# Low parts of nineteen projection tiles: from VectorE to GpSimd

**Profile.** The page is one execution under the profiler, slowest core; times in us unless marked ns, Lnnn a source line. Parts: engine busy times, 40 slices in busy tenths (PEclk is TensorE's granted clock), DMA queues, the critical chain, the costliest instruction groups (busy, mean ns, idle before and its releaser), DMA issues.

```text
span 1612.8 us, 27293 instructions
## 1 busy us (share of the span) xinstructions
PE 1553.0 (96%) x10213; PEld 1257.3 (78%) x10214; DVE 1321.4 (82%) x1098; ACT 1069.4 (66%) x1011; POOL 315.3 (20%) x262
## 2 busy tenths in 40 slices
PE   5999999987989999999999999999999999999996
PEld 4677777775868888888888888888888888888885
DVE  5556656555499999999999999999999999999996
ACT  4635353434367877777777777777777777777774
POOL 6200000000145312211211222122222112212210
PEclk9999999997989999999999999999999999999998
DMA  6110101005399999999999999999999999999992
GB/s 191 50 54 27 54 28 44 12 2 200 136 363 388 363 389 382 385 382 380 379 376 372 384 390 375 376 368 375 376 377 384 387 375 372 376 362 384 381 377 112
DMA packets 98189, 463.21 MB, mean 287 GB/s; under 512 B 11136, under 2 KB 37792, under 8 KB 48848
## 3 DMA queue, kind: packets, MB, share of 16 engines
q1 hardware_dynamic: 86032, 429.59, 67.9%
q0 software_dynamic: 12096, 32.75, 7.7%
HBM read 448.51 MB, written 22.69 MB: 292 GB/s over the span
## 4 chain that ended last, share of the span: by engine, by line
PE 74%; DVE 1%; DMA 1%; issue 0%; ACT 0%; DVEq 0%; POOLq 0%
PE psum L1919 29%; PE psum L1922 14%; PE psum L1947 14%; PE psum L1952 7%; PE psum L1317 3%; PE psum L1901 2%; PE psum L1909 2%; PE psum L1935 1%; DVE w_pieces_lo L1741 0%; DMA xg<-h_rows,gath_i 0%; PE psum L2037 0%; PE psum L1333 0%; PE psum L1325 0%; DVE x L1863 0%; DMA w_pieces<-in_w_out 0%
## 5 line engine op out<-in xcount | busy, mean ns | idle before, releaser
L1741 DVE TENSOR_TENSOR w_pieces_lo<-w_pieces,w_pieces_hi 128x2048 fp32r<-128x2048 f32 x384 | 867.3, 2286 | 79.9 <-ACT w_pieces_hi L1605 79.8
L1605 ACT ACTIVATE w_pieces_hi<-w_pieces 128x2048 fp32r<-128x2048 f32 x384 | 736.2, 1919 | 220.7 <-PE psum L1922 156.7
L1919 PE MATMUL psum<-w_pieces_hi,xh 128*128 128x512 f32 x1024 | 284.5, 400 | 0.0
L1919 PE MATMUL psum<-w_pieces_hi,xl 128*128 128x512 f32 x1024 | 274.4, 390 | 0.0
L1922 PE MATMUL psum<-w_pieces_lo,xh 128*128 128x512 f32 x1024 | 274.2, 389 | 0.0
L1919 PEld LDWEIGHTS psum<-w_pieces_hi,xl 128*128 128x128 f32 x1024 | 192.3, 188 | 41.3
L1922 PEld LDWEIGHTS psum<-w_pieces_lo,xh 128*128 128x128 f32 x1024 | 192.2, 188 | 40.2
L1919 PEld LDWEIGHTS psum<-w_pieces_hi,xh 128*128 128x128 f32 x1024 | 185.5, 189 | 45.1 <-issue 11.3
L1545 POOL DMA_INDIRECT sum_rows<-ys,this_i x30 | 114.5, 3815 | 423.8 <-ACT ys L1625 423.5
L1947 PE MATMUL psum<-w_pieces_hi,ah 128*128 128x512 f32 x512 | 158.0, 390 | 0.1
L1947 PE MATMUL psum<-w_pieces_hi,al 128*128 128x512 f32 x512 | 157.7, 389 | 0.0
(11 more groups left out here) (369 smaller groups left out, 1915.1 us busy)
## 6 DMA issues: line engine op xcount, KB each, us to landing
w_pieces<-in_mlp_w SPq DMA_DIRECT2D x384, 1024.0 KB, 7.9
w_raw<-in_w_in SPq DMA_DIRECT2D x26, 512.0 KB, 4.0
w_pieces<-in_w_out SPq DMA_DIRECT2D x8, 512.0 KB, 9.1
sum_rows<-x POOLq DMA_DIRECT2D x5, 512.0 KB, 3.7
chunk_work<-in_x SPq DMA_DIRECT2D x4, 512.0 KB, 5.6
x<-in_x SPq DMA_DIRECT2D x4, 512.0 KB, 13.6
h_rows<-w_pieces POOLq DMA_DIRECT2D x4, 512.0 KB, 3.5
x<-sum_rows POOLq DMA_DIRECT2D x4, 512.0 KB, 11.5
```

The source lines that it names most:

```text
L1605: nc.scalar.activation(hi[:, p % RING], raw[:, raw_slot(b, p)].rearrange("p r n -> p (r n)"), ACT.Copy).then_inc(s_hi, 1)
L1741: nc.vector.tensor_tensor(lo[:, p % RING], raw[:, raw_slot(b, p)].rearrange("p r n -> p (r n)"), hi[:, p % RING].bitcast(F32), ALU.subtrac ...
L1919: nc.tensor.matmul(bank(up_bank(b) + c), a[:, k, :], hi[:, p % RING, c * 512:(c + 1) * 512], start=False, stop=False)
```

**Old kernel.**

| what | value |
|---|---|
| median of 3 runs | 1616.17 us (1615.53 to 1617.78) |
| profiled execution, its own time | 1614.44 us |
| its span | 1612.8 us |
| TensorE busy | 1553.0 us (96%) |
| VectorE busy | 1321.4 us (82%) |
| ScalarE busy | 1069.4 us (66%) |
| GpSimd busy | 315.3 us (20%) |
| mean granted TensorE clock | 0.988 |

**Computes.**

```python
h = rmsnorm(x, attn_norm_w[l])
p = h @ w_in[l]                       # 1024 x 3328: 26 tiles of 128 columns
q, k, v, p_rw = jnp.split(p, [DA_WIDTH, 2 * DA_WIDTH, 3 * DA_WIDTH], axis=-1)
...                                   # rotary embedding of q and k, lam
o_da = diff_attention(q, k, v, lam, lam_init, subln_w[l])
o_rw = rwkv7_group(p_rw, ...)         # recurrent mixing, 8 heads of 64
x = x + jnp.concatenate([o_da, o_rw], axis=-1) @ w_out[l]
h = rmsnorm(x, ffn_norm_w[l])
x = x + moe_ffn(h, ...)               # 32 experts, top 4
```

**Change tried.** The subtractions of tiles 7 to 25 are taken out of VectorE's list and stand, in the same order, at the end of GpSimd's. Those of tiles 0 to 6 stay. Semaphores, buffers and the other engines' lists are as they were.

```diff
@@ def _(pool):
         pool.wait_ge(s_emptied, 16)
+        for n in range(LEAD + 2, IN_TILES):
+            pool.wait_ge(s_whi, n + 1)
+            nc.gpsimd.tensor_tensor(w_lo[:, n % 3], w_raw[:, n % 2], w_hi[:, n % 3].bitcast(F32), ALU.subtract).then_inc(s_wlo, 1)
@@ def _(dve):
             nc.vector.tensor_tensor(khat[:], k_, pi_[:], ALU.mult).then_inc(DV.sem, DV.step("khat"))
-            split(n0 + 2)
...
             level_added(0)
-            if more:
-                split(n0 + 3)
...
             level_added(2)
-            if more:
-                split(n0 + 4)
...
             level_added(4)
-            if more:
-                split(n0 + 5)
             largest(3)
-            if more:
-                split(n0 + 6)
             weights(3)
...
-            if more:
-                split(n0 + 7)
             dve.wait_ge(PE.sem, PE.reached(j, "o_turn"))
```

**Effect.** The edit cost 0.6% of the run time.

The changed kernel takes 1625.97 us (median of 6 runs, 1621.89 to 1627.34), against 1616.04 us before (6 runs, 1614.67 to 1617.78): a ratio of 1.006 with a 95% interval from 1.0049 to 1.0071. It is 9.9 us slower. The profiled execution took 1625.71 us, its span is 1624.1 us, its mean granted clock 0.984.

A forecast was written before the change was run, and what follows sets the result against it. TensorE was taken to set the pace in the mixing stage, about 55 to 345 us, with most of VectorE's freed 23 us off the path. 1616.2 less 3 gave 1613.3 us, range 1609.0 to 1618.0.

The forecast's parts named there:

- I charge nothing for the sharing of memory: Mixing stage: GpSimd's subtractions beside VectorE add 0 us, since VectorE's subtractions between 20 and 55 us took no longer.
- The gain of 3 us: Subtractions among the levels no longer delay TensorE: 0.25 us plus about 0.75 us in each of three pairs.
- The estimate of 3.0 to 3.4 us: Length of each moved subtraction on GpSimd, from its 1.5 to 1.7 us for half as many elements.
- lateness of the low parts: Tile 7's low part, tightest place, four times: 3.4 us just fit in 3.89 us; all other low parts come earlier.
- The strongest way to the other side: GpSimd needs about 5 us per tile, third tiles 1.3 us late, VectorE slowed: about 1621 us; slower by over 0.2%: 0.16.

**Why the prediction was wrong.**

The prediction was 1613.3 us, with a range up to 1618.0; the kernel takes 1625.97 us. The main cause of the 9.9 us: while GpSimd runs one of its 2.4 us subtractions, a VectorE operation with two inputs in SBUF that starts after it waits until it is over. Three such waits cost 0.48 us each on the path, two cost 2.1 us each, and TensorE, which idled 2.2 us at each of the two, then ran for a while at the lower of its two clocks, 1.2 instead of 2.4 GHz, about 4.5 us in all by the timelines. With the low parts of tiles 7, 13, 19 and 25 alone, the third of each pair, made by VectorE again, the kernel took 1616.39 us, as before the change.

- "I charge nothing for the sharing of memory" is the step that failed: a term put at nothing, which measured 5.6 us of held operations on the path and about 4.5 us of half clock behind them. It rested on VectorE's own subtractions from 20 to 55 us, said to take no longer than later ones, by a mean of 1.23 us over 25. But only six of the 25 ran beside a busy GpSimd, and who waits depends on who started first. At 48.35 us GpSimd's two-input operation had started first and was almost over, and VectorE's subtraction took 1.45 us instead of 1.22. At 26.00 us VectorE had started first, and the trace of before shows who paid:

```profile
26.00 1.23 DVE L536 TENSOR_TENSOR w_lo_sb<-w_raw,w_hi_sb 128x1024 fp32r<-128x1024 f32 x1
```

```profile
26.28 2.08 POOL L357 TENSOR_TENSOR qr<-sc,qr 128x512 f32<-128x512 f32 x1
...
30.11 1.30 POOL L357 TENSOR_TENSOR qr<-sc,qr 128x512 f32<-128x512 f32 x1
```

  GpSimd's operation started 0.28 us after VectorE's and took 2.08 us, where the same operation took 1.30 us at 30.11 us. A mean over one engine's instructions hid it. The Trainium skill states the rule, in the page "SBUF — State Buffer", sections "SBUF: two separate sides" and "Who interferes with whom": a VectorE instruction with two SBUF inputs contends with a GpSimd instruction that reads SBUF, not with one that only writes it, and whoever starts first has the shared port for the whole instruction. For GpSimd's subtractions and memsets the traces agree: VectorE's product took 2.77 to 2.89 us for 0.69 us behind a subtraction and 0.69 us beside a memset, and masks with one input in PSUM kept their 0.41 us beside a subtraction. For a GpSimd operation with one input they agree only in part, and here the measurement decides. In the trace of before, a VectorE subtraction that started 0.88 us into such an operation of 1.50 us was not held:

```profile
45.46 1.50 POOL L356 TENSOR_SCALAR sc<-cosb 128x512 f32<-128x512 f32 x1
```

```profile
46.34 1.23 DVE L536 TENSOR_TENSOR w_lo_sb<-w_raw,w_hi_sb 128x1024 fp32r<-128x1024 f32 x1 [6.64 <-ACT w_hi_sb L375]
```

  One that started 0.21 us into another such operation of 1.49 us, in the changed kernel at 35.61 us, took 1.48 us. So the one-input operation held VectorE early in its length and no longer in its second half.

- The gain of 3 us, 0.25 and about 0.75 us in each of three pairs from subtractions removed among the levels, did not come. With fifteen of the nineteen subtractions off VectorE and nothing held on the path, the kernel took 1616.39 us against 1616.36 before the change. VectorE's idle time before a row maximum in the first pair was 0.39 us before the change (first row) and is 1.52 us behind it (second row): the 1.1 us that the subtraction had taken turned into a wait for TensorE. I had read TensorE's short waits as the price of the subtraction ahead of them; they are the return time of one engine's result to the other, and stand without it (3.0 us for the small statistics, before and after).

```profile
93.95 0.69 DVE L583 TENSOR_REDUCE ast<-psum 128x2 f32<-128x512 f32 x1 [0.39 <-PE psum L813]
```

```profile
94.72 0.69 DVE L586 TENSOR_REDUCE ast<-psum 128x2 f32<-128x512 f32 x1 [1.52 <-PE psum L805]
```

- The estimate of 3.0 to 3.4 us for GpSimd's subtraction was too high: it took 2.4 us. The rows it was scaled from, 1.5 to 1.7 us for half as many elements, are means with waits for VectorE in them; the same operations took 1.28 to 1.30 us where nothing held them. The Trainium skill, "GPSIMD Engine Reference", section "3. Performance versus the Vector engine", has GpSimd 1.96 times slower than VectorE at a `tensor_tensor` addition of float32; here the subtraction's medians, 2.39 us over 1.22 us, give the same ratio.

- That lateness of the low parts would cost nothing was right: no wait of TensorE for a low part is among the waits of the changed kernel, and the tightest, that of tile 13, was there 1.4 us ahead of its first product. Not all others came earlier, as was said: those of tiles 12, 18 and 24 were there 12.5 us ahead instead of 13.7, which costs nothing either.

- The strongest way to the other side named a slowed VectorE, but beside a GpSimd operation of 5 us, as an addition to lateness. The direction was there, with a chance of only 0.16. Not foreseen at all was how the loss builds up. Being 0.48 us late put VectorE 0.13 us behind GpSimd at the next meeting, where it is 0.34 us ahead in the kernels without that lateness; this turned an operation that costs nothing into one that costs 2.1 us and the clock. With only the subtractions of tiles 8, 14 and 20, the fourth of each pair, on GpSimd the kernel took 1616.10 us, and with only these three taken back 1617.28 us: each part of the change is all but free, and together they cost 9.9 us. With eleven spare matmuls put into TensorE's wait the changed kernel took 1622.61 us, 3.4 us less, at a granted clock of 1.00 in that stretch instead of 0.60.

Settled only in the profiled executions is the share of the clock. From the held product (`rkv<-khat,rkv`) to the level product behind it (`chunk_work<-chunk_work,psum`) the second and the third pair took 11.11 us before the change, 16.54 and 15.32 us in the changed kernel, and 13.95 us each with TensorE's wait filled: 2.57 us for the holds and 0.27 us for the added matmuls. What the changed kernel lost beyond the holds, 2.86 and 1.62 us, is the half clock. The medians give less: 3.4 us, and about 0.5 us more for the added matmuls. How often the clock fell in executions that were not profiled is open. One of the six of the changed kernel took only 1621.89 us, 5.9 us over before, at a mean granted clock of 0.988 as before the change; that would fit the holds without the half clock, but there is no trace of it.

The two profiled executions differ by 11.3 us, more than the medians. In the one of the change the clock also fell at 58 us, behind a wait of 2.48 us for ScalarE and ahead of GpSimd's first subtraction, and TensorE lost about 1.7 us by it. The same wait stands in the trace of before, without the fall, and the clock fell there in kernels that took no longer than before, such as the one with only tiles 8, 14 and 20 on GpSimd. So this fall is not counted as the change's. It left TensorE late in the first pair and hid the held operation there: in the two profiled executions in which GpSimd had tile 7 and the clock did not fall at 58 us, the first pair took 11.45 us from product to level product against 11.09 before the change, 0.4 us more.

**What to carry to other kernels.**

Before work moves from VectorE to GpSimd, list what VectorE does at the moments when the moved operations will run: each of its operations with two inputs in SBUF can be held until a GpSimd operation that reads two inputs from SBUF is over, up to 2.2 us here, while those with an input in PSUM were not held. Place GpSimd's operation so that VectorE's critical two-input operations start first, and leave more room than the 0.34 us of this kernel, which a delay of 0.48 us turned round. And ask first whether the freed time lies on the path: 23 us of VectorE's work gave nothing here.

**What the runs showed of the hardware.**

- The granted clock fell to half (1.2 of 2.4 GHz) behind 2.2 us in which TensorE was idle, in the second and in the third pair; it had been at 1.00 for over 70 us before each. With the 2.2 us filled with matmuls it stayed at 1.00. Behind another wait, of 2.48 us at 56 us, it fell in some profiled executions and not in others.
- A GpSimd subtraction of a tile from itself (128x1024, float32) took 1.9 us, one of two different tiles into rounded float32 2.4 us, and a memset of the same size 1.0 us (1.97 us for two).
- Whichever engine was held, VectorE (0.69 us became 2.89) or GpSimd (1.30 us became 2.08), the trace has the wait inside the instruction's length: as a longer operation and as busy time, not as idle time or as a wait.
- A GpSimd operation with one input in SBUF (128x512, 1.50 us) did not hold a two-input VectorE operation that started 0.88 us into it.
